# The first weight block of each Strassen stage as plain products, and the output by chunks

**Profiler page.** How to read it: one execution, slowest core, us unless ns; L and a number is a source line. 1 busy time by engine, 2 the same in 40 slices (tenths; PEclk the granted TensorE clock), 3 DMA queues, 4 the chain that set the end, 5 groups by cost and what they waited for, 6 DMA issues and landing times.

```text
span 2121.3 us, 35380 instructions
## 1 busy us (share of the span) xinstructions
PE 1986.3 (94%) x12808; PEld 1801.0 (85%) x12808; DVE 1117.4 (53%) x1593; ACT 683.1 (32%) x1226; POOL 1010.8 (48%) x662
## 2 busy tenths in 40 slices
PE   6799999999999977999979999969999999899997
PEld 5799999999999977999978886748777777788885
DVE  5545444444555557433378870294444444454445
ACT  5322222222121223222288981242222222221212
POOL 4745445454444425444477763264454544553440
PEclk8899999999999997999999999979999999999999
DMA  3122222223322201233322112002222222243221
GB/s 121 31 89 65 84 75 80 84 65 125 120 80 99 80 21 40 95 105 112 103 72 82 62 51 60 21 5 84 78 75 84 71 83 84 85 139 104 79 89 80
DMA packets 164785, 167.65 MB, mean 79 GB/s; under 512 B 7921, under 2 KB 130801, under 8 KB 164737
## 3 DMA queue, kind: packets, MB, share of 16 engines
q1 hardware_dynamic: 164736, 166.99, 24.6%
HBM read 126.74 MB, written 40.22 MB: 79 GB/s over the span
## 4 chain that ended last, share of the span: by engine, by line
PE 44%; issue 28%; POOL 16%; DVE 5%; ACT 5%; DMA 1%; POOLq 0%; ACTq 0%; DVEq 0%; SPq 0%
PE psum L1216 14%; PE psum L1217 14%; PE psum L1218 14%; POOL arena L528 13%; PE psum L1243 2%; POOL arena L534 2%; ACT scratch L867 1%; ACT arena L832 1%; DVE plain L957 1%; DVE arena L965 1%; DVE scratch L1136 1%; DVE psum L938 1%; DVE plain L945 1%; ACT psum L869 1%; DMA scratch<-w_out_dram 0%
## 5 line engine op out<-in xcount | busy, mean ns | idle before, releaser
L1216 PE MATMUL psum<-arena 128*128 128x260 f32 (+4 forms) x4008 | 1292.5, 322 | 92.9 <-DVE arena L965 23.5
L1218 PE MATMUL psum<-arena 128*128 128x260 f32 (+4 forms) x4008 | 1269.1, 317 | 0.0
L1217 PE MATMUL psum<-arena 128*128 128x260 f32 (+4 forms) x4008 | 1268.3, 316 | 0.0
L1216 PEld LDWEIGHTS psum<-arena 128*128 128x128 f32 x4008 | 766.6, 191 | 165.3 <-issue 54.3
L1218 PEld LDWEIGHTS psum<-arena 128*128 128x128 f32 x4008 | 765.7, 191 | 47.7
L1217 PEld LDWEIGHTS psum<-arena 128*128 128x128 f32 x4008 | 766.1, 191 | 46.6 <-issue 3.6
L528 POOL TENSOR_TENSOR arena<-scratch,arena 128x512 fp32r<-128x512 f32 x368 | 508.9, 1407 | 538.6 <-ACT arena L679 538.6
L990 DVE SCALAR_TENSOR_TENSOR h<-psum,h 128x260 f32<-128x260 f32 (+1 forms) x528 | 272.2, 516 | 230.3 <-PE psum L1218 230.3
L679 ACT ACTIVATE arena<-scratch 128x512 fp32r<-128x512 f32 x392 | 223.3, 621 | 524.3 <-DMA scratch<-w_in_dram 263.8
L1005 DVE TENSOR_TENSOR scratch<-scratch 128x512 f32<-128x512 f32 x212 | 252.0, 1189 | 246.3 <-POOL arena L528 219.6
L1002 DVE TENSOR_TENSOR scratch<-scratch,psum 128x520 f32<-128x520 f32 (+1 forms) x280 | 192.9, 689 | 325.4 <-PE psum L1218 310.2
(11 more groups left out here) (72 smaller groups left out, 989.9 us busy)
## 6 DMA issues: line engine op xcount, KB each, us to landing
scratch<-w_in_dram SPq DMA_DIRECT2D x88, 512.0 KB, 4.8
scratch<-w_out_dram SPq DMA_DIRECT2D x22, 1024.0 KB, 4.9
qkv<-scratch SPq DMA_DIRECT2D x48, 260.0 KB, 2.1
scratch<-w_qkv_dram SPq DMA_DIRECT2D x24, 512.0 KB, 4.7
scratch<-qkv SPq DMA_DIRECT2D x24, 512.0 KB, 3.8
hidden<-scratch SPq DMA_DIRECT2D x44, 260.0 KB, 2.1
scratch<-hidden SPq DMA_DIRECT2D x11, 1040.0 KB, 5.0
hidden<-scratch SPq DMA_DIRECT2D x44, 256.0 KB, 2.1
```

What stands on the lines that cost most here:

```text
L1216: nc.tensor.matmul(dst, wh, xh, start=start, stop=False, skip_group_check=True)
L1217: nc.tensor.matmul(dst, wh, xl, start=False, stop=False, skip_group_check=True)
L1218: return nc.tensor.matmul(dst, wl, xh, start=False, stop=stop, skip_group_check=True)
```

**Starting point.**

| what | value |
|---|---|
| median of 3 runs | 2125.33 us (2123.5 to 2128.35) |
| the profiled execution | 2123.26 us, span 2121.3 us |
| TensorE (PE) busy | 1986.3 us, 94% of the span |
| VectorE (DVE), ScalarE (ACT), GpSimd (POOL) busy | 1117.4, 683.1, 1010.8 us |
| mean granted TensorE clock | 0.975 |
| chain that ended last, by engine | PE 44%, issue 28%, POOL 16%, DVE 5%, ACT 5%, DMA 1% |

**Computes.**

```python
D_MODEL, SEQ, N_META, D_FF, SB_HEADS, SB_DIM = 1024, 1024, 16, 2816, 8, 128
def rmsnorm(x, gain):
    y = x * lax.rsqrt(jnp.mean(x * x, axis=-1, keepdims=True) + RMS_EPS)
    return y * gain
def swiglu_ffn(u, w_in, w_out):                 # w_in 1024 x 5632, w_out 2816 x 1024
    gate, up = jnp.split(u @ w_in, 2, axis=-1)
    return (jax.nn.silu(gate) * up) @ w_out
h = h + 0.5 * swiglu_ffn(rmsnorm(h, ffn1_norm), ffn1_w_in, ffn1_w_out)
h = h + stick_breaking_attention(rmsnorm(h, mix_norm), w_qkv, w_o, valid)   # w_qkv 1024 x 3072
h = h + 0.5 * swiglu_ffn(rmsnorm(h, ffn2_norm), ffn2_w_in, ffn2_w_out)
return rmsnorm(h, final_norm)[:, FRONT:]
```

**Patch.** In every stage, weight block 0 (the first gate and up blocks) is computed by eight plain products of quarters (`PLAIN`), ahead of the Strassen units, which now number 21, 11 and 21. The first four plain products use the two quarters of the first half of the tokens (B11, B21), the last four those of the second half (B12, B22). ScalarE splits the four weight quarters (`p_hi`, `p_lo`); block 1 is then loaded into the same staging buffer and becomes the first unit. VectorE makes B12 and B22 before any combination. The low parts of the activations are dealt out anew: VectorE makes whole sets (20 low parts in a stage, 11 before), GpSimd 12 in FFN1 and 16 in the others (17 before). The squares' buffer has two places instead of three. In FFN2, the last two turns of the second projection are ordered by chunk: first all of the first 512 tokens, then the rest; transposes, squares and scales of the first four output tiles stand between the groups of the second half, and the last four tiles are stored in halves.

```diff
+UNITS = tuple(blocks - 1 for blocks in BLOCKS)
-MADE = (0, 4, 2, 3, 1, 5, 6)
-REGION_OF = (range(7), (2, 4, 1, 5, 3, 6, 0), range(7))
+MADE = (0, 4, 2, 3, 1, 5, 6)
+SPLIT = (0, 4, 7, 6, 2, 3, 1, 5)
+REGION_OF = ((0, 1, 2, 3, 4, 5, 6, 1), (4, 6, 0, 2, 5, 1, 3, 6), (0, 1, 3, 4, 2, 5, 6, 1))
-LO_BY_DVE = ((0, 1), (0, 3), (4, 1), (4, 3), (2, 3), (3, 3), (1, 3), (5, 1), (5, 3), (6, 1), (6, 3))
+LO_BY_DVE = ((4, 6, 3, 1, 5), (6, 3, 1, 5), (6, 3, 1, 5))
+LO_BY_POOL = ((0, 7, 2), (0, 4, 7, 2), (0, 4, 7, 2))
+PLAIN = (((0, 0), 0, "a"), ((1, 0), 0, "c"), ((0, 1), 4, "a"), ((1, 1), 4, "c"),
+         ((0, 0), 7, "b"), ((1, 0), 7, "d"), ((0, 1), 6, "b"), ((1, 1), 6, "d"))
...
+OUT_AT = {17: ((0, 0), (0, 1)), 20: ((1, 0), (1, 1)), 23: ((2, 0), (2, 1)), 25: ((3, 0), (3, 1)),
+          29: ((4, 0), (5, 0)), 30: ((6, 0),), 31: ((7, 0), (4, 1), (5, 1), (6, 1), (7, 1))}
+TOTAL_AT = {19: 0, 22: 1, 25: 2, 27: 3}
+SCALE_AT = {20: 0, 23: 1, 26: 2, 28: 3}
...
         @block.gpsimd
...
+                plain_weights(n)
+                if n == FFN1:
+                    rows_lo(n, 0)
                 pool.wait_ge(s["w_loaded"], 32)
                 mix(s3, a11, a21, ALU.subtract)
...
                 mix(s2, a21, a11, ALU.subtract)
...
+                weight_lo(n, 0, 1)
+                weight_lo(n, 4, 2)
+                if n != FFN1:
+                    rows_lo(n, 0)
+                    rows_lo(n, 4)
+                rows_lo(n, 7)
+                rows_lo(n, 2)
+                weight_lo(n, 2, 3)
+                weight_lo(n, 1, 4)
...
         @block.scalar
...
                 def first_unit():
-                    split_rows(n, 4)
+                    split_rows(n, 7)
+                    plain_gate(0)
+                    split_rows(n, 6)
+                    split_rows(n, 2)
+                    act.wait_ge(s["mixed"], 3)
+                    first_weight(2)
+                    first_weight(1)
+                    split_rows(n, 3)
+                    plain_gate(1)
+                    first_weight(5)
+                    first_weight(3)
+                    split_rows(n, 1)
                     copy_x(0)
-                    split_rows(n, 2)
+                    split_rows(n, 5)
                     first_out(0)
-                    for v in (3, 1, 5, 6):
-                        split_rows(n, v)
...
         @block.vector
...
             def combinations(n):
...
                 rows(n, "B12")
-                if n != FFN2:
-                    rows_lo(n, 0, (1, 3))
-                combine(n, "T1", "B12", "B11")
-                rows_lo(n, 4, (1, 3))
                 rows(n, "B22")
-                rows_lo(n, 2, (3,))
-                combine(n, "T3", "B22", "B12")
-                combine(n, "T2", "B22", "T1", over_split=2)
-                rows_lo(n, 3, (3,))
-                combine(n, "T4", "B21", "T2", over_split=4)
-                rows_lo(n, 1, (3,))
-                rows_lo(n, 5, (1, 3))
-                rows_lo(n, 6, (1, 3))
+                rows_lo(n, 6)
+                combine(n, "T1", "B12", "B11", over_split=0)
+                combine(n, "T3", "B22", "B12", over_split=7)
+                combine(n, "T2", "B22", "T1", over_split=6)
+                combine(n, "T4", "B21", "T2")
+
+                dve.wait_ge(norms[n]["un"], STEPS_TO["T4"] + HK)
+                plain_up(0)
+                rows_lo(n, 3)
+                plain_up(1)
+                rows_lo(n, 1)
+                rows_lo(n, 5)
...
         @block.tensor
...
+                def plain_unit():
+
                     if n == QKV:
                         ffn_over(pe, FFN1)
                     elif n == FFN2:
                         pe.wait_ge(o_added, 2 * KT)
+                    for i, ((half, up), v, name) in enumerate(PLAIN):
+                        weights_of, ins = ring[:, PLAIN_SLOT[half, up]], inputs(n, v)
+                        if i < 4:
+                            pe.wait_ge(s["p_lo"], list(PLAIN_SLOT).index((half, up)) + 1)
+                        elif i == 4:
+
+                            pe.wait_ge(norms[n]["un"], STEPS_TO["B22"] + HK)
+                        for k in range(HK):
+                            lo_made(pe, n, v, k)
...
+                        last.then_inc(s["p_used"], 1)
...
+            def last_turns():
+
+                s, groups = ffns[FFN2], 2 * KT * (FF_PAIRS - 2)
+                for q in range(4 * KT):
+                    part, dt = divmod(q, KT)
+                    at, turn, j = part // 2 * BANK, FF_PAIRS - 2 + part % 2, 1 - part % 2
+                    if dt == 0 and part < 2:
+                        pe.wait_ge(s["d_lo"], turn + 1)
+                        pe.wait_ge(s["h_lo"], turn + 1)
+                    pe.wait_ge(s["added"], groups + q - 3)
...
+                    last.then_inc(s["down"], 1)
+                    for half_row in OUT_AT.get(q, ()):
+                        transpose_out(*half_row)
```

More of the change, by code:

```diff
@@ L177, in build @@
         plain_x = plain("plain_x", 6 * 1024, (META_TILE + 1) * D_MODEL)
-        plain_regions = {j: plain(f"plain{j}", 6 * 1024 + (PRODUCTS - 1 - j) * 4160, 4160) for j in (0, 3, 5, 6)}
+        plain_regions = {j: plain(f"plain{j}", 6 * 1024 + (PRODUCTS - 1 - j) * 4160, 4160) for j in range(1, 6)}
         arena = sbuf("arena", [P, 35392], F32R)
@@ L226, in target @@
             return banks(n, UNIT_BANKS[n][name])
-        sq_half = [piece(scratch, 4096, 3, HALF[n]) for n in range(3)]
+        sq_half = [piece(scratch, 4112, 2, HALF[n]) for n in range(3)]
         raw_gu = piece(scratch, 0, 2, KT, P)
@@ L347, in load_x, with weight_blocks @@
                 sp_eng.dma_start(x_tiles[0:rows, t, :], src).then_inc(x_loaded[t], 16)
-            def load_weights(n, u):
[L352 to L356, removed]
+            def weight_blocks(n, block):
+                w_in = (w1_in, w_qkv, w2_in)[n]
+                return [w_in[:, bass.ds((block + far) * P, P)].rearrange("(k p) f -> p k f", p=P)
+                        for far in (0, BLOCKS[n])]
@@ L357, in load_weights, with store_plain @@
                 sp_eng.dma_start(raw_gu[:, 0], gate).then_inc(s["w_loaded"], 16)
-                if not isinstance(u, int):
-                    sp_eng.wait_ge(s["w_lo"], PRODUCTS * u - 2)
+                sp_eng.wait_ge(s["w_lo"], PRODUCTS * u - 2)
                 sp_eng.dma_start(raw_gu[:, 1], up).then_inc(s["w_loaded"], 16)
+            def store_plain(n):
+                s, half = ffns[n], HALF[n]
+                if n == QKV:
+                    parts_of = (("p_gate", 1, 0, half, g0), ("p_up", 1, BLOCKS[QKV], half, u0),
+                                ("p_gate", 2, 0, 0, c22), ("p_up", 2, BLOCKS[QKV], 0, g1))
+                else:
+                    parts_of = (("p_up", 1, 0, 0, u0), ("p_up", 2, 0, half, c22))
+                for done, count, tile, begin, src in parts_of:
+                    rows = (qkv_dram if n == QKV else hidden_dram)[tile * P:(tile + 1) * P, begin:begin + half]
+                    sp_eng.wait_ge(s[done], count)
+                    sp_eng.dma_start(rows, src[:, 0:half]).then_inc(s["stored"], 16)
@@ L411, in _ @@
                 load_x(t)
-            load_weights(0, 0)
+            load_plain(FFN1)
             ffn(FFN1)
@@ L443, in load_wo @@
                     .then_inc(wo_loaded[dt % 2], 16)
-            load_weights(QKV, 0)
+            load_plain(QKV)
+            load_first(QKV)
+            store_plain(QKV)
             with sp_eng.Fori(0, UNITS[QKV] - 1) as u:
@@ L510, in first_weights @@
                 mix(s2, a21, a11, ALU.subtract)
[L511 to L514, removed]
+                weight_lo(n, 0, 1)
[7 more added lines that the diff above has]
+                weight_lo(n, 1, 4)
                 pool.wait_ge(s["w_lo"], 4)
                 mix(s2, a12, s2, ALU.subtract)
[L517 to L536, removed]
+                weight_lo(n, 5, 5)
+                weight_lo(n, 3, 6)
                 for at, v in enumerate((0, 6, 1, 2, 4, 5)):
[L539 removed]
+                    weight_lo(n, v, 7 + at)
                 with pool.Fori(1, UNITS[n] - 1) as u:
                     for at, v in enumerate((3, 0, 6, 1, 2, 4, 5)):
[L542 removed]
+                        weight_lo(n, v, PRODUCTS * u + 6 + at)
             def last_weight_lo(n, v, count):
@@ L665, in norm_halves @@
                         if n == FFN2 and KT * c + at == RING_FREE + 1:
-                            meanwhile()
-                        if n != FFN1 and c == 1 and at == KT - 2:
+                            plain_weights(n)
+                        if (n, c, at) in ((QKV, 1, KT - 2), (FFN2, 1, HK)):
                             split_rows(n, 0)
+                        if (n, c, at) == (FFN2, 1, KT - 2):
+                            early_weights(n)
+                            split_rows(n, 4)
                         tile_ready(c, kt)
                         square(c, kt, KT * c + at)
+                    if n == FFN1 and c == 0:
+                        plain_weights(n)
```

(126 more changed lines are left out.)

258 lines of the change are left out of this document (170 added, 88 removed).

**Outcome.** Run time went down by 1.6%.

| kernel | median | lowest to highest | executions |
|---|---|---|---|
| before | 2125.52 us | 2123.5 to 2128.35 | 4 |
| after | 2090.7 us | 2088.9 to 2093.69 | 4 |

The ratio is 0.9837, with a 95% interval of 0.982 to 0.9854: 34.8 us or 1.6% less, clear of the noise. The profiled execution after took 2091.31 us with a span of 2089.4 us, 31.9 us less than the span before.

What follows compares the result with a forecast made beforehand. The prediction took each stage's first Strassen unit to be bound by making its inputs, not by TensorE. Gains of 15, 15 and 13 us in the stages and about 4 in the tail sum to 47 us: 2078 us, 80% range 2060 to 2100.

Steps and rivals of the forecast that it cites:

- the plain block would fill a wait: First unit of each stage: plain block plus first unit need at least 42.6 us of TensorE (40.0 in FFN2), about the first unit's former time.
- a stage would overshoot by 5 to 7 us: Each stage's start: the longer input chain takes 5 to 7 us off the 20 us of the unit saved.
- the stages' gains: Whole stages, unit saved less overshoot: 15 us in FFN1, 15 in QKV and 13 in FFN2.
- nine more low parts: VectorE's input chain per stage: 20 low parts instead of 11, nine more at 1.5 us, 13.5 us.
- idle times: VectorE in the first units: idle 10.3 us in FFN1, 4.2 in QKV, 3.1 in FFN2, taking up part of the added work.
- The output: 4 us expected: Tail after the last product: half of ScalarE's and VectorE's work goes under the last products, 44 transposes precede TensorE's end; about 4 us gained.
- The strongest way to a slower kernel: Each stage: contended VectorE and GpSimd operations stretch combinations by more than 20 us, ending at about 2135 us; slower 0.05.

**Why the prediction was right in sign, and where its sum missed.**

**That the plain block would fill a wait: right, and the main cause of the gain.** Each stage gave up one Strassen unit, 20 us at loop speed, for a block of eight plain products, put where TensorE had been waiting for the combinations. With three quarters of that block's matmuls left out (16 to 17 us of TensorE's time a stage at loop speed), the kernel took 2086.5 us instead of 2090.7, and TensorE ended its long wait in each stage only 0.2 to 0.4 us sooner, counted from VectorE's second reciprocal of the stage: the matmuls run in time that would have been spent waiting. Of the 31.9 us between the two profiled executions, 27.5 had come by the end of FFN2's units.

**That a stage would overshoot by 5 to 7 us: the step that failed, by size and in its source.** The forecast took 20 us for the unit saved, less this overshoot, and so 15, 15 and 13 us as the stages' gains. The traces show 11.4 up to the end of FFN1's units, 8.6 from there to the start of attention, and 7.5 for attention and FFN2 together: 27.5 of 43. In terms of the forecast that is an overshoot of about 8.6, 11.4 and 12.5 us.

Its source was nine more low parts (what a float32 operand leaves behind its high part) on VectorE at 1.5 us, set against VectorE's idle time. Only FFN1 has nine more (20, where there were 11); QKV and FFN2 have 16. Their price came in FFN1 alone: VectorE's low parts grew there from 11.9 to 25.7 us, but went from 14.5 to 13.7 in QKV and from 14.4 to 10.4 in FFN2. And the forecast's own terms, 13.5 us less idle times of 10.3, 4.2 and 3.1, leave 3, 9 and 10 us; how 5 to 7 came out of them is not worked out.

What the forecast did not cost is the order of the work. The second product of the first Strassen unit needs only a raw quarter, but it waits until ScalarE has copied a bank of the plain block, and that copy waits for VectorE's second read-out of the block, which stands behind all of VectorE's subtractions for the activations' combinations T1 to T4 and behind eight low parts. There TensorE stood still for 6.9 us in FFN1, 12.3 in QKV and 12.5 in FFN2, and came back at a granted clock of 0.50, with 11 matmuls in 2 us instead of 19. In the six traced kernels that have the plain block, TensorE restarts 0.1 us behind the end of this copy in every stage.

**Why VectorE's list is long in QKV and FFN2: VectorE and GpSimd do not work there side by side.** VectorE's subtractions of T3 took 1.75 us each in QKV while GpSimd subtracted; those of T4 took 0.63 when it rested. In FFN1 VectorE kept its 0.63 us, and four low parts on GpSimd, 1.27 us each when alone, took 14.67 us. With T1's four low parts left out of each stage, the kernel took 2075.5 us, and the stops of QKV and FFN2 fell to 5.9 and 6.3 us. With the same four moved from GpSimd to VectorE it took 2082.2 us: these two stops fell to 8.5 and 8.6 us, although VectorE had more to do, and in FFN1, where VectorE had not been slowed, the stop grew to 9.2 us. So both the count of VectorE's operations and the other engine's work set the list, and in QKV and FFN2 the second weighs more.

The kernel before had this already. The same subtractions in its first units of FFN1 and FFN2 (busy us, mean ns):

```profile
L957 DVE TENSOR_TENSOR plain<-plain 128x520 f32<-128x520 f32 x12 | 7.5, 685 | 0.0
...
L957 DVE TENSOR_TENSOR plain<-plain 128x512 f32<-128x512 f32 x12 | 13.9, 1221 | 0.0
```

All sixteen subtractions took 17.7 us in QKV before and 17.8 after, 16.4 and 19.8 in FFN2. The forecast took the slowed price for the new low parts, kept the slowed subtractions as they were, and named GpSimd's work without pricing it.

The Trainium skill, page "SBUF — State Buffer", section "Who interferes with whom", states that a VectorE instruction with two inputs in SBUF contends with a GpSimd instruction that reads SBUF, and that "Issue order, not op shape, decides who blocks." The trace agrees with the first (0.63 us alone, 1.75 us beside GpSimd). Of the second it bears out that the shape does not decide: identical instructions showed both outcomes in FFN2, where T3 took 6.90 us in the kernel after and 2.49 us with the output put back to its old form. That the order decides, no run here shows: in both, GpSimd's first low part of T1 began 1.4 us behind VectorE's first subtraction.

**The order on VectorE: not seen.** The second read-out of the plain block stood behind T3's four low parts, though the plain block had long been done. With the read-out ahead of them the kernel took 2082.8 us, and TensorE's stops were 2.3 and 2.4 us shorter in QKV and in FFN2; more was not to be had in QKV, as ScalarE began the copy 2.4 us after the read-out, behind splits of its own. No run moved ScalarE's copy, or took away its wait.

**The output: 4 us expected, 4.4 us in the traces.** From FFN2's last weight to the end the kernel after took 4.4 us less. Behind the last product 22.0 us became 12.1, and the turns ahead of it grew by some 5.5 us with 44 transposes in them, as counted. With the old output put back, the same stretch took 7.1 us more than in the kernel after; five traces with the new output have 269.3 to 271.4 us there, two with the old one 273.9 and 276.6. So the sign holds in all seven traces, and the size lies between 2.5 and 7.3 us. The whole time does not show it: with the old output the kernel took 2089.1 us, not the 2095 expected, and in the traced execution FFN2's first unit ran faster (a stop of 6.3 us instead of 12.5).

**The strongest way to a slower kernel,** combinations stretched by over 20 us a stage, did not come. Its mechanism did, at a smaller price: with T1's low parts left out, VectorE's list from B22's low parts to the second read-out was 6.5 and 6.3 us shorter in QKV and FFN2, and the same in FFN1.

Left open: what decides whether VectorE and GpSimd alternate or VectorE goes first throughout, and whether executions of one kernel differ in it.

**What to carry to other kernels.**

When an engine waits for inputs at the start of a stage, work that needs only the raw inputs can be put there, even if it is the dearer form of the work; what its matmuls really cost is seen by leaving most of them out. Then look at what the new work hands on: here its last read-out stood late in another engine's list, and the next product hung on it. Where a trace names no releaser, or one that the code does not wait for at that place, follow the wait through the code. Low parts dealt out between VectorE and GpSimd are not a division in two where both read SBUF: one of each took 1.75 us together in QKV, against 0.63 and 1.27 alone, so look in the trace for operations of one form with two durations.

**What was not expected of the hardware.**

GpSimd can be held through a whole run of VectorE's operations, not just through one: in FFN1 an operation that takes 1.27 us alone began at 57.10 us and ended at 66.69, 1.2 us after VectorE's subtractions, which follow one another without a gap, were done at 65.5 us. In QKV the same operations on the two engines alternated, 1.75 and 1.7 us each. Of the two, the held form left the shorter stop in FFN2 (6.3 against 12.5 us).
